# Reordering VectorE's side work in the first layer, and sliding means on GpSimd in the second, in a two-layer hybrid transformer block

## The chip, the cores and the metric

The kernel runs on one core of one Trainium2 chip. The metric is the device time of one execution in microseconds (us). A core has TensorE (PE, with its weight loads listed as PEld), VectorE (DVE), ScalarE (ACT), GpSimd (POOL) and SyncE (SP, here only the issuer of DMAs). Each engine works through its own instruction stream in order, and streams meet only at semaphores, so an instruction that waits holds up all that stands behind it on its engine.

## What is computed

Two layers over x of 512 tokens x 1024 channels, fp32. Each layer projects the normed x with w_in into the inputs of four mixers of 256 channels, joins them with w_out, adds a cross attention to a memory of 256 rows, and adds a gated feed-forward part.

```python
h = rmsnorm(x, norm_mix[l])
ua, cq, ckv, kr, qc, kc, vc, ud = jnp.split(h @ w_in[l], IN_SPLITS, axis=-1)
ya = conformer_conv(ua, ...)        # 31 causal taps on each of 256 channels
yb = mla(cq, ckv, kr, ..., cos, sin, positions)      # rope; mask from positions
yc = diff_attention(qc, kc, vc, positions, rel_bias, ...)
yd = multiscale_pool(ud, ...)       # sliding means over 2, 4, 8, 16 tokens
x = x + jnp.concatenate([ya, yb, yc, yd], axis=-1) @ w_out[l]
x = x + memory_cross_attention(rmsnorm(x, norm_xa[l]), mem, ...)
x = x + conv_glu_ffn(rmsnorm(x, norm_ffn[l]), ...)
...
cos, sin = jnp.cos(ang), jnp.sin(ang)     # ang = positions * inv_freq
win = cs[:, 1:, g] - cs[:, lo, g]         # cs: running sum of ud; then / cnt, - ud
```

## The kernel before

**Weights.** Activations lie channels first: 8 tiles of 128 channels x 512 tokens. Every weight matrix streams from memory in chunks of 128 output columns (`raw`, 128x1024). ScalarE rounds a chunk to its upper part (`hi(n)`, L506, writes `wh`), VectorE subtracts that from `raw` for the lower part (`lo(n)`, L862, writes `wl`), and TensorE multiplies three times for each of 8 tiles (L1355, L1357, L1358). So `lo(n)` must be done before the first matmuls of chunk n need it. There are two slots for weights and two G banks for results; VectorE's `scaled(n)` (L888) evicts chunk n times the row `rbc`, which holds the inverse root mean square of each token.

**The first layer's start.** w_in is 15 chunks, n = 0 to 14. While TensorE works on chunks 0 and 1, the sums of squares are finished: ScalarE takes a root (L515), VectorE inverts it (`inverse("stat_mix")`, L878, tile `thin`), TensorE spreads it over the partitions (`row_of`, L1409), ScalarE copies it to `rbc` (L520), and VectorE's first `scaled(0)` and then `lo(2)` follow. Beside the chunks the first layer computes things the second reuses: indicator tiles for the relative bias (`indicators`, L960 on VectorE, L539 on ScalarE, summed by TensorE's L1423), the rotary angles (`reduce_angles`, L1010 to L1020, whose sine ScalarE takes for `rope`), four causal mask tiles (`mask_tile`, L1025), and the memory rows times their inverse root (`memf` x `mroot`).

**The loop over n.** VectorE's order is written out by hand: for n = 0 to 11 `scaled(n)`, `lo(n + 2)`, and then side work, among it `latents` (L915 to L922), `pool_window` (L934 to L949, the sliding means, tiles `psa`, `psb` into `ud`) and `convolve(count)`, which takes the next `count` of the 62 depthwise taps (L902 the first of each half, L904 the rest; tile `acc`) from a list. A table in the code gives the count for each n. After the loop come the four `qm` products (L1080, `uq` x `rope`), then chunks 12 to 14, then `split_mem` (L1086, lower part of the memory rows).

**Attention.** In steps t = 0 to 19 TensorE alternates the chunks of wk and wv (n = 15 + t) with scores: L1521 for the differential heads, L1529 for the rotary heads (mla), transposes L1543, values L1554. VectorE's step t holds negatives (L1109: scores plus bias or mask from PSUM, with the row minimum), the rest of the taps, `lo(16 + t)`, inverse sums (L1116) and scalings of probabilities (L1169, L1170, L1182). TensorE's scores of a step go into PSUM banks that the negatives have to have read. TensorE's L1388 is any other small product (uq, k, pool, statistics).

**GpSimd.** It accumulates squares (L485) at the layers' ends, zeroes two paddings (L458, L459), and later in the layer takes the lower parts of some wv chunks (L472) and casts (L466).

Of the kernel before, what the change touches and what calls it, by code (L numbers as in the profile page):

```python
# [25 lines left out]
ALU = mybir.AluOpType  # L26
AX = mybir.AxisListType

P = 128
D = 1024  # L30
S = 512
# [5 lines left out]
PPAD = 15  # L37
# [31 lines left out]
CCOLS = {}  # L69
# [103 lines left out]
def block_program(nc, xT, memT, pos, const, vecs, small, w_first, w_main, w_up, w_down, w_last, out):  # L173
    with ExitStack() as ctx:
# [120 lines left out]
        def v(name, j=0, w=1):  # L295
# [20 lines left out]
            "w_load0", "w_load1", "w_hi", "w_lo", "half_of_w_hi", "half_of_w_lo", "g_full", "g_freed_by_dve",  # L316
            "g_freed_by_act", "v_full", "v_freed_by_dve", "v_freed_by_act", "dve_steps",             "memf_in", "cross_maxima", "root_of_stat", "root_inverted", "gate_out", "pads_zeroed", "glu_done",
            "cq_squared", "mem_hi", "mem_lo", "x_parts_used", "conv_done", "centred", "centred_squared",
# [22 lines left out]
        def layer_program(layer):  # L341

            own, prev = layer_sems[layer], layer_sems[layer - 1] if layer else None
            (w_load0, w_load1, w_hi, w_lo, half_hi, half_lo, g_full, g_dve, g_act, v_full, v_dve, v_act,
             dve_steps, memf_in, xmax, root, root_inv, gate_out, pads, glu_done, cq_sq, m_hi, m_lo,
             a_used, acc_done, cent, cent_sq, silu, ud_done, y_hi, y_lo, lam_in, s_full, s_seen, e_done,
# [105 lines left out]

            def gpsimd(pool):
                if first:
                    pool.memset(lf[:], 0.0).then_inc(tab_zero, 1)
                    pool.memset(rel_rows[:], 0.0).then_inc(tab_zero, 1)
                    pool.memset(rope[0:64, :], 1.0)
                pool.memset(conv_in[:, :, 0:CPAD], 0.0).then_inc(pads, 1)  # L458
                pool.memset(ud[:, :, 0:PPAD], 0.0).then_inc(pads, 1)  # L459

                def upper(n):
# [24 lines left out]


                for n in POOL_LO:
                    if n in POOL_HI:
                        upper(n)  # L490
                    lower(n)
# [363 lines left out]
            def vector(dve):  # L855
# [172 lines left out]
                if first:  # L1028
                    tables()
                    indicators(0)  # L1030
                    lo(0)
                    for i in range(2):
                        split_x(i, 0, c("g0", i))
                    indicators(1)
                    for i in range(2, KT):
                        split_x(i, 0, c("g0", i))
                    lo(1)
                    indicators(2)
                for n in range(12):
                    if n == 0:  # L1040
# [5 lines left out]
                    lo(n + 2)  # L1046
                    if first and 4 <= n < 8:
                        reduce_angles(n - 4)
                    if first and n == 10:
                        dve.wait_ge(mem_root, 1)  # L1050
                        step(dve.reciprocal(mroot[:], mroot[:]))
                    if n == 9:
                        latents()
                    if n in (9, 10):
                        pool_window(n - 9)
                    if n in (1, 3):
# [17 lines left out]
                    if n >= 2 and first:  # L1074
                        convolve({2: 3, 3: 3, 4: 3, 5: 8, 6: 4, 7: 4, 8: 4, 9: 2, 10: 3, 11: 0}[n])
                    elif n >= 2:
                        convolve({2: 3, 3: 3, 4: 5, 5: 5, 6: 5, 7: 5, 8: 8, 9: 1, 10: 1, 11: 1}[n])

                for h in range(4):
                    dve.tensor_tensor(qm(h), v_wait(f"uq{h}"), rope[:], ALU.mult).then_inc(v_dve, 1)  # L1080
                    convolve((1 if h < 3 else 0) if first else (2 if h < 3 else 12))

# [6 lines left out]
                if first:  # L1089
                    indicators(14)  # L1090
                    for k in range(KT):
                        dve.tensor_tensor(memf[:, k, :], memf[:, k, :], mroot[:], ALU.mult).then_inc(mem_scaled, 1)
                    for i in range(4):
                        mask_tile(i)
                    convolve(4)
                scaled(12, places[12])
                if first:
                    indicators(15)
                lo(14)
                convolve(3)  # L1100
                scaled(13, places[13])
                lo(N_WK)
                for k in range(KT - 1):
                    split_mem(k)
                def negatives(kind, u, m, dst, add, scale):

                    k = u if kind == "mla" else 16 + 2 * u + m
                    dve.wait_ge(s_full, MAP_AT[kind, u, m] + 1)
                    dve.tensor_tensor_reduce(dst, SC[m], add, -scale, 3e38, ALU.add, ALU.min,  # L1109
                                             mins[:, k:k + 1]).then_inc(s_seen, 1)  # L1110
# [37 lines left out]
                for t in range(STEPS):  # L1148
# [6 lines left out]
                    if t == 0:  # L1155
# [4 lines left out]
                                                      ALU.subtract, ALU.subtract))  # L1160
                        convolve(len(taps) - 9 if first else len(taps))
                    if 1 <= t < 4:
                        convolve(3)
                    if 1 <= t < 17:
# [13 lines left out]
                    if 2 <= t < 18:  # L1178
                        u = t - 2
                        e = ering[:, u % RING, :]  # L1180
                        inverse_sums("mla", u, slice(u, u + 1))
                        dve.tensor_scalar(e, e, rec[:, u:u + 1], None, ALU.mult).then_inc(scaled_in, 1)  # L1182
                    if t in (1, 2):
                        i = t - 1
# [715 lines left out]
```

## Time and profile before

| | us |
|---|---|
| median of 3 runs | 1639.1 (1638.87 to 1641.92) |
| the profiled execution | 1634.98 |
| span of its profile | 1633.2 |
| TensorE busy | 1580.6 |
| VectorE busy | 1018.3 |
| ScalarE busy | 730.5 |
| GpSimd busy | 140.1 |

The times are of executions on one core. The span is that of the instructions in the profiled execution; 1.8 us of its own time lie around it. Busy time is summed over the span, and an engine that is busy part of the time may still be the one waited for in a given stretch, which the waits and the timelines tell.

### The profile page before, as it was taken

The numbers are of one execution on the slowest core, as the hardware profiler recorded it, in microseconds if no ns is written. First come the engines' busy times: TensorE is split into PE (matmuls) and PEld (weight loads), VectorE is DVE, ScalarE is ACT, GpSimd is POOL, SyncE is SP. The second block draws the span as 40 slices with busy tenths as digits, with TensorE's granted clock in tenths as the row PEclk, the third lists the DMA queues.
The fourth block names the chain that finished last, engine by engine and source line by source line (L and its number), as shares of the span: only waits on it lengthen the run. The fifth ranks groups of instructions, "written<-read, shape, count | busy, mean of one in ns | idle before, by whom it ended". The sixth has DMA issues, their size and how long they took to land.

```text
span 1633.2 us, 21919 instructions
## 1 busy us (share of the span) xinstructions
PE 1580.6 (97%) x7934; PEld 1233.4 (76%) x7934; DVE 1018.3 (62%) x1583; ACT 730.5 (45%) x1137; POOL 140.1 (9%) x96
## 2 busy tenths in 40 slices
PE   7999899999999999999999999999999999999997
PEld 4764577787688888888788577768768888888886
DVE  6796876443447736745768987644344773674574
ACT  6785567432444423423452266743244441442342
POOL 0000024120020000000020002422003000000002
PEclk9997899999999999999999899999999999999999
DMA  5232332122023222222242133212202322222222
GB/s 203 99 110 72 110 117 78 52 91 90 21 83 103 103 91 98 95 94 100 77 164 100 55 105 109 98 52 91 90 13 90 103 90 97 97 99 95 93 87 91
DMA packets 45438, 151.31 MB, mean 93 GB/s; under 512 B 5040, under 2 KB 5296, under 8 KB 44720
## 3 DMA queue, kind: packets, MB, share of 16 engines
q1 hardware_dynamic: 45360, 150.24, 26.8%
q8 instruction: 53, 0.87, 0.2%
q14 instruction: 25, 0.20, 0.0%
HBM read 142.88 MB, written 7.34 MB: 92 GB/s over the span
## 4 chain that ended last, share of the span: by engine, by line
PE 90%; DVE 6%; ACT 2%; issue 1%; DMA 0%; DVEq 0%; SPq 0%; ACTq 0%
PE psum L1355 25%; PE psum L1358 24%; PE psum L1357 24%; PE psum L1388 4%; PE psum L1543 2%; PE psum L1554 2%; PE psum L1521 2%; PE psum L1529 2%; DVE acc L904 1%; PE psum L1423 1%; PE psum L1397 1%; DVE wl L862 1%; PE psum L1409 1%; ACT wh L506 1%; PE psum L1676 1%
## 5 line engine op out<-in xcount | busy, mean ns | idle before, releaser
L506 ACT ACTIVATE wh<-raw 128x1024 fp32r<-128x1024 f32 x226 | 239.4, 1059 | 569.3 <-PE psum L1358 557.8
L1355 PE MATMUL psum<-a_hi,wh 128*128 128x512 f32 x1072 | 423.2, 395 | 0.9 <-DVE a_lo L927 0.8
L1358 PE MATMUL psum<-a_hi,wl 128*128 128x512 f32 x1072 | 417.5, 389 | 0.0
L1357 PE MATMUL psum<-a_lo,wh 128*128 128x512 f32 x1072 | 417.3, 389 | 0.0
L862 DVE TENSOR_TENSOR wl<-raw,wh 128x1024 fp32r<-128x1024 f32 x222 | 271.9, 1225 | 126.4 <-ACT wh L506 126.2
L1355 PE MATMUL psum<-b_hi,wh 128*128 128x512 f32 x608 | 241.6, 397 | 8.2 <-DVE x_sb L1233 4.4
L1355 PEld LDWEIGHTS psum<-a_hi,wh 128*128 128x128 f32 x1072 | 201.4, 188 | 50.5 <-issue 5.4
L1358 PE MATMUL psum<-b_hi,wl 128*128 128x512 f32 x608 | 238.1, 392 | 0.0
L1357 PE MATMUL psum<-b_lo,wh 128*128 128x512 f32 x608 | 238.0, 391 | 0.0
L1358 PEld LDWEIGHTS psum<-a_hi,wl 128*128 128x128 f32 x1072 | 201.2, 188 | 42.3
L1357 PEld LDWEIGHTS psum<-a_lo,wh 128*128 128x128 f32 x1072 | 201.5, 188 | 41.9 <-issue 1.2
L1233 DVE TENSOR_TENSOR x_sb<-x_sb,psum 128x512 f32<-128x512 f32 (+1 forms) x80 | 54.9, 687 | 175.1 <-PE psum L1358 175.1
L1355 PEld LDWEIGHTS psum<-b_hi,wh 128*128 128x128 f32 x608 | 114.9, 189 | 37.8 <-issue 6.5
L1357 PEld LDWEIGHTS psum<-b_lo,wh 128*128 128x128 f32 x608 | 115.0, 189 | 24.2 <-issue 1.0
L1358 PEld LDWEIGHTS psum<-b_hi,wl 128*128 128x128 f32 x608 | 114.8, 189 | 24.4
L888 DVE TENSOR_TENSOR up<-psum,rbc 128x512 f32<-128x512 f32 x88 | 60.9, 692 | 89.1 <-PE psum L1358 84.4
L904 DVE SCALAR_TENSOR_TENSOR acc<-conv_in,vec,acc 128x512 f32<-128x512 f32 x120 | 90.1, 750 | 3.5
L1355 PE MATMUL psum<-mems,wh 128*128 128x256 f32 x256 | 81.8, 319 | 7.1 <-DVE wl L862 7.1
L472 POOL TENSOR_TENSOR wl<-raw,wh 128x1024 fp32r<-128x1024 f32 x20 | 47.9, 2397 | 390.7 <-ACT wh L506 389.4
L485 POOL TENSOR_TENSOR ssum<-ssum,sqx 128x512 f32<-128x512 f32 x41 | 69.8, 1702 | 133.7 <-ACT sqx L529 133.7
L1357 PE MATMUL psum<-mems,wh 128*128 128x256 f32 x256 | 73.0, 285 | 0.0
L1358 PE MATMUL psum<-mems,wl 128*128 128x256 f32 x256 | 73.0, 285 | 0.0
(212 smaller groups left out, 1883.1 us busy)
## 6 DMA issues: line engine op xcount, KB each, us to landing
raw<-in_w_main SPq DMA_DIRECT2D x106, 512.0 KB, 3.2
raw<-in_w_up SPq DMA_DIRECT2D x88, 512.0 KB, 3.2
raw<-in_w_down SPq DMA_DIRECT2D x32, 512.0 KB, 3.2
raw<-in_w_last SPq DMA_DIRECT2D x16, 384.0 KB, 2.9
bias_scratch<-ptr SPq DMA_DIRECT2D x16, 256.0 KB, 3.4
bias<-bias_scratch SPq DMA_DIRECT2D x16, 256.0 KB, 3.8
sw<-in_small SPq DMA_DIRECT2D x2, 1152.0 KB, 6.2
raw<-in_w_first SPq DMA_DIRECT2D x4, 512.0 KB, 4.6
```

Source lines behind the costliest of these rows:

```text
L472: pool.tensor_tensor(wl[:, slot(n % 2)].rearrange("p k m -> p (k m)"), raw[:, slot(n % 2), :], wh[:, slot(n % 2)].rearrange("p k m -> p (k ...
L485: pool.tensor_tensor(ssum[:], ssum[:], sqx[:, k % 2, :], ALU.add).then_inc(ss_in, 1)
L506: act.activation(wh[:, slot(b)].rearrange("p k m -> p (k m)")[:, 0:width], raw[:, slot(b), 0:width], ACT.Copy).then_inc(w_hi, 1)
L862: dve.tensor_tensor(wl[:, slot(b)].rearrange("p k m -> p (k m)"), raw[:, slot(b), :], wh[:, slot(b)].rearrange("p k m -> p (k m)").bitcast ...
L888: dve.tensor_tensor(dst, G[slot(b)], rbc[:], ALU.mult).then_inc(g_dve, 1)
L904: ins = dve.scalar_tensor_tensor(acc[:, i, :], win, w, acc[:, i, :], ALU.mult, ALU.add)
L1233: dve.tensor_tensor(x_sb[:, at, :], x_sb[:, at, :], G[slot(b)].rearrange("p (o s) -> p o s", o=1), ALU.add).then_inc(g_dve, 1)
L1355: pe.matmul(out_ap, wh[:, slot(b), k, :], his[:, k, :], start=((begin or first) and i == 0), stop=False)
L1357: pe.matmul(out_ap, wh[:, slot(b), k, :], los[:, k, :], start=False, stop=False)
L1358: last = pe.matmul(out_ap, wl[:, slot(b), k, :], his[:, k, :], start=False, stop=(end and i == len(tiles) - 1))
L1388: last = pe.matmul(ps[rows, cols], lhs, rhs, start=(i == 0), stop=(i == len(pairs) - 1))
L1521: pe.matmul(SC[m], qk[rows, h // 2, qb * P:qb * P + P], qk[rows, 2 + h // 2, :], start=True, stop=True).then_inc(s_full, 1)
```

## The change

In the **first layer** VectorE's instructions stay the same in kind and number and change places. The nine instructions of the angles and the four masks, which stood in the loop (n = 4 to 7) and behind the memory scaling, stand ahead of the loop. `pool_window(1)` stands behind the `qm` products, not at n = 10. The 62 taps are dealt out anew: more in the loop and around chunks 12 to 14, fewer in attention. In the **second layer** both `pool_window` move to GpSimd as `window_sums` and `window_differences`, ahead of its other work there, and VectorE's taps are dealt out anew too. GpSimd waits for the same evictions (`g_dve` 8 and 9) as VectorE's version, and TensorE waits for `ud_done` as before.

```diff
             def gpsimd(pool):
+                def window_sums(i):
+                    pool.wait_ge(g_dve, 8 + i)
+                    u = ud[:, i, :]
+                    step(pool.tensor_tensor(psa[:, 0:526], u[:, 1:527], u[:, 0:526], ALU.add))
+                    if i == 0:
+                        step(pool.tensor_tensor(psb[64:P, 0:524], psa[64:P, 2:526], psa[64:P, 0:524], ALU.add))
+                    else:
+                        step(pool.tensor_tensor(psb[:, 0:524], psa[:, 2:526], psa[:, 0:524], ALU.add))
+                        step(pool.tensor_tensor(psa[:, 0:520], psb[:, 4:524], psb[:, 0:520], ALU.add))
+                        step(pool.tensor_tensor(psb[64:P, 0:512], psa[64:P, 8:520], psa[64:P, 0:512], ALU.add))
+                def window_differences(i):
...
+                    for rows, win, o in wins:
...
+                        pool.tensor_tensor(win[rows, o:o + 16], win[rows, o:o + 16], inv16, ALU.mult)
+                        step(pool.tensor_scalar(win[rows, o + 16:o + S], win[rows, o + 16:o + S], invw, None,
+                                                ALU.mult))
+                        pool.tensor_tensor(u[rows, PPAD:PPAD + S], win[rows, o:o + S], u[rows, PPAD:PPAD + S],
+                                           ALU.subtract).then_inc(ud_done, 1)
+                if not first:
+                    pool.wait_ge(pads, 2)
+                    for i in range(2):
+                        window_sums(i)
+                        window_differences(i)
...
             def vector(dve):
...
                     lo(1)
                     indicators(2)
+                    for i in range(4):
+                        reduce_angles(i)
+                    for i in range(4):
+                        mask_tile(i)
...
-                    if first and 4 <= n < 8:
-                        reduce_angles(n - 4)
...
-                    if n in (9, 10):
-                        pool_window(n - 9)
+                    if first and n == 9:
+                        pool_window(0)
...
-                        convolve({2: 3, 3: 3, 4: 3, 5: 8, 6: 4, 7: 4, 8: 4, 9: 2, 10: 3, 11: 0}[n])
+                        convolve({2: 3, 3: 4, 4: 5, 5: 9, 6: 5, 7: 5, 8: 6, 9: 1, 10: 1, 11: 0}[n])
                     elif n >= 2:
-                        convolve({2: 3, 3: 3, 4: 5, 5: 5, 6: 5, 7: 5, 8: 8, 9: 1, 10: 1, 11: 1}[n])
+                        convolve({2: 2, 3: 2, 8: 7, 9: 2, 10: 3, 11: 3}.get(n, 4))
...
-                    convolve((1 if h < 3 else 0) if first else (2 if h < 3 else 12))
+                    convolve(0 if first else (2 if h < 3 else 16))
...
+                    pool_window(1)
                     for k in range(KT):
...
-                    for i in range(4):
-                        mask_tile(i)
-                    convolve(4)
+                    convolve(1)
...
-                convolve(3)
+                convolve(6 if first else 3)
...
                     split_mem(k)
+                    if first and k in (0, 2, 4):
+                        convolve(1)
...
-                        convolve(len(taps) - 9 if first else len(taps))
-                    if 1 <= t < 4:
-                        convolve(3)
+                        convolve(0 if first else len(taps))
...
                         dve.tensor_scalar(e, e, rec[:, u:u + 1], None, ALU.mult).then_inc(scaled_in, 1)
+                    if first and t < 4:
+                        convolve(4 if t == 0 else 3)
```

The order in which each engine's instructions stand shows three places. The rows are line, operation, output and inputs with their shape; line numbers of the changed kernel are 37 higher at L862 (`lo`) and L904 (taps), 40 higher at L1109.

VectorE at the first layer's start, from `lo(1)` on, before:

```order
L862 TENSOR_TENSOR wl<-raw,wh 128x1024
L960 TENSOR_SCALAR ind_a<-posf,cst 128x512 x6
L878 RECIPROCAL thin<-thin 128x4
L888 TENSOR_TENSOR sqx<-psum,rbc 128x512
L862 TENSOR_TENSOR wl<-raw,wh 128x1024
```

And changed:

```order
L899 TENSOR_TENSOR wl<-raw,wh 128x1024
L997 TENSOR_SCALAR ind_a<-posf,cst 128x512 x6
L1047 TENSOR_SCALAR rtmp<-posf,cst 64x512
L1048 TENSOR_SCALAR turns<-rtmp,cst 64x512
L1050 TENSOR_SCALAR turns<-turns 64x512
L1051 TENSOR_SCALAR turns<-turns 64x512
L1054 SCALAR_TENSOR_TENSOR rtmp<-turns,rtmp 64x512 x3
L1056 TENSOR_SCALAR turns<-rtmp,cst 64x512
L1057 TENSOR_SCALAR turns<-turns,cst 64x512
L1062 TENSOR_SCALAR mask<-posf 128x512 x4
L915 RECIPROCAL thin<-thin 128x4
L925 TENSOR_TENSOR sqx<-psum,rbc 128x512
```

Thirteen instructions stand between the indicators and the reciprocal `thin`.

VectorE in the first layer's attention, from the eviction of chunk 14 (`vct`) through t = 0 into t = 1, before:

```order
L888 TENSOR_TENSOR vct<-psum,rbc 128x512
L1159 SCALAR_TENSOR_TENSOR lam<-lam,vec 128x1
L904 SCALAR_TENSOR_TENSOR acc<-conv_in,vec,acc 128x512 x9
L862 TENSOR_TENSOR wl<-raw,wh 128x1024
L1109 ISA dring,mins<-psum,bias_98 128x512
L1109 ISA mins 128x1
L1109 ISA dring,mins<-psum,bias_98 128x512
L1109 ISA mins 128x1
L904 SCALAR_TENSOR_TENSOR acc<-conv_in,vec,acc 128x512 x3
L1116 RECIPROCAL rec<-sums 128x2
L1169 TENSOR_SCALAR dring<-dring,rec,lam 128x512
L1170 SCALAR_TENSOR_TENSOR dring<-dring,rec 128x512
```

And changed:

```order
L925 TENSOR_TENSOR vct<-psum,rbc 128x512
L1199 SCALAR_TENSOR_TENSOR lam<-lam,vec 128x1
L899 TENSOR_TENSOR wl<-raw,wh 128x1024
L941 SCALAR_TENSOR_TENSOR acc<-conv_in,vec,acc 128x512 x4
L1149 ISA dring,mins<-psum,bias_98 128x512
L1149 ISA mins 128x1
L1149 ISA dring,mins<-psum,bias_98 128x512
L1149 ISA mins 128x1
L1156 RECIPROCAL rec<-sums 128x2
L1207 TENSOR_SCALAR dring<-dring,rec,lam 128x512
L1208 SCALAR_TENSOR_TENSOR dring<-dring,rec 128x512
```

Nine taps ahead of `lo(16)` are gone and four stand behind it; the three taps of t = 1 stand later in their step, behind its `lo`, and so in t = 2 and 3.

GpSimd at the second layer's start, before:

```order
L458 MEMSET conv_in 128x2x30
L459 MEMSET ud 128x2x15
L472 TENSOR_TENSOR wl<-raw,wh 128x1024 x2
L466 CAST wh<-raw 128x1024
L472 TENSOR_TENSOR wl<-raw,wh 128x1024
```

And changed:

```order
L461 MEMSET ud 128x2x15
L468 TENSOR_TENSOR psa<-ud 128x526
L470 TENSOR_TENSOR psb<-psa 64x524
L486 TENSOR_TENSOR psa<-psa,cst 64x16
L487 TENSOR_SCALAR psa<-psa,cst 64x496
L489 TENSOR_TENSOR ud<-psa,ud 64x512
L486 TENSOR_TENSOR psb<-psb,cst 64x16
L487 TENSOR_SCALAR psb<-psb,cst 64x496
L489 TENSOR_TENSOR ud<-psb,ud 64x512
L468 TENSOR_TENSOR psa<-ud 128x526
L472 TENSOR_TENSOR psb<-psa 128x524
L473 TENSOR_TENSOR psa<-psb 128x520
```

Eighteen instructions stand between the memset and the lower parts `wl`; twelve are shown (the memset and eleven of them).

## Rows read from the trace of the kernel before

**Rows 1.** Page of the profile: TensorE's busy time, share of the span and instructions.

```profile
PE 1580.6 (97%) x7934; PEld 1233.4 (76%) x7934; DVE 1018.3 (62%) x1583; ACT 730.5 (45%) x1137; POOL 140.1 (9%) x96
```

**Rows 2.** Waits of TensorE, 0 to 200 us: releaser, total us, times.

```profile
PE psum L1355 <- DVE wl L862: 5.6, 1, 5.6
PE psum L1388 <- ACT km L616: 3.3, 1, 3.3
...
PE psum L1521 <- DVE mins L1109: 2.1, 2, 1.6
```

**Rows 3.** Waits of TensorE, 800 to 1050 us.

```profile
PE psum L1388 <- DVE qm L1080: 2.6, 1, 2.6
```

**Rows 4.** Timeline of VectorE, first layer: start us, us, operation, xcount, [idle before <- releaser].

```profile
28.30 2.82 DVE L960 TENSOR_SCALAR ind_a<-posf,cst 128x512 bf16<-128x512 f32 x6
33.22 0.18 DVE L878 RECIPROCAL thin<-thin 128x4 f32<-128x4 f32 x1 [2.10 <-ACT thin L515]
...
60.64 0.49 DVE L1010 TENSOR_SCALAR rtmp<-posf,cst 64x512 f32<-64x512 f32 x1
...
81.63 2.13 DVE L1017 SCALAR_TENSOR_TENSOR rtmp<-turns,rtmp 64x512 f32<-64x512 f32 x3
...
139.77 1.67 DVE L1025 TENSOR_SCALAR mask<-posf 128x512 bf16<-128x512 f32 x4
```

**Rows 5.** Timeline of TensorE near 33 us, the same columns.

```profile
33.60 1.05 PE L1409 MATMUL psum<-cst,thin 128*128 128x128 f32 x8
```

**Rows 6.** Stretches of 1 us: us, PE, PEld, DVE, ACT, POOL busy, PEclk, DMA share, GB/s.

```profile
174.00:175.00 1.00, 0.00 (x0) 0.00 (x0) 0.96 (x2) 0.15 (x1) 0.00 (x0) 0.71 0.08 33
...
181.00:182.00 1.00, 1.00 (x8) 0.76 (x6) 1.00 (x4) 0.00 (x0) 0.00 (x0) 0.87 0.00 0
...
932.00:933.00 1.00, 1.00 (x4) 0.34 (x3) 0.96 (x2) 0.59 (x1) 0.00 (x0) 0.91 0.00 0
```

**Rows 7.** Timeline of VectorE, first layer's attention.

```profile
168.09 7.05 DVE L904 SCALAR_TENSOR_TENSOR acc<-conv_in,vec,acc 128x512 f32<-128x512 f32 x9
...
198.11 0.68 DVE L1109 CUSTOM_DVE_ANT_0 ering<-psum,mask 128x512 f32<-128x512 f32 x1
...
200.45 0.68 DVE L1109 CUSTOM_DVE_ANT_0 dring<-psum,ssum 128x512 f32<-128x512 f32 x1
```

**Rows 8.** Timeline of TensorE, first layer's attention.

```profile
176.46 0.58 PE L1355 MATMUL psum<-mems,wh 128*128 128x256 f32 x1 [5.62 <-DVE wl L862]
...
181.97 0.68 PE L1355 MATMUL psum<-mems,wh 128*128 128x256 f32 x1
...
198.85 1.13 PE L1521 MATMUL psum<-qk 32*128 32x512 f32 x4 [0.47 <-DVE mins L1109]
...
202.86 1.02 PE L1529 MATMUL psum<-km,qm 128*128 128x512 f32 x2
```

**Rows 9.** Timeline of ScalarE, first layer's attention.

```profile
174.85 1.06 ACT L506 ACTIVATE wh<-raw 128x1024 fp32r<-128x1024 f32 x1 [5.77 <-DMA raw<-in_w_main]
```

**Rows 10.** Timeline of VectorE while GpSimd adds, 822 to 837 us.

```profile
823.35 1.87 DVE L927 SCALAR_TENSOR_TENSOR a_lo<-x_sb,vec,a_hi 128x512 fp32r<-128x512 f32 x1
...
835.58 0.74 DVE L927 SCALAR_TENSOR_TENSOR a_lo<-x_sb,vec,a_hi 128x512 fp32r<-128x512 f32 x1
```

**Rows 11.** Timeline of GpSimd in the same stretch.

```profile
823.38 1.29 POOL L485 TENSOR_TENSOR ssum<-ssum,sqx 128x512 f32<-128x512 f32 x1 [2.19 <-ACT sqx L529]
```

**Rows 12.** Timeline of VectorE, second layer.

```profile
906.88 0.71 DVE L934 TENSOR_TENSOR psa<-ud 128x526 f32<-128x526 f32 x1
...
910.48 0.75 DVE L904 SCALAR_TENSOR_TENSOR acc<-conv_in,vec,acc 128x512 f32<-128x512 f32 x1
...
921.35 0.69 DVE L1080 TENSOR_TENSOR qm<-psum,rope 128x512 f32<-128x512 f32 x1
...
956.76 3.12 DVE L904 SCALAR_TENSOR_TENSOR acc<-conv_in,vec,acc 128x512 f32<-128x512 f32 x4
```

## Prediction before the changed kernel's time was seen

> **What bounds the kernel.** I read the page first, where TensorE is to be seen busy for 97% of the span [rows 1]. A change to side work can then only close a gap of TensorE or open one, so the next view is the list of TensorE's waits in the two stretches in question. In the first layer it stands 5.6 us once for VectorE's lower part L862, 3.3 us for ScalarE's `km`, and 2.1 us in two pieces for negatives L1109 [rows 2]. In the second it stands 2.6 us once for VectorE's `qm` [rows 3]. The timelines of VectorE then give the place and duration of each moved piece, and the stretches of one microsecond show the clock after such a gap.
>
> The clock counts here. TensorE stood still for the 5.6 us before it resumed at 176.46 [rows 8]; its granted clock fell to 0.71 within 174 to 175 and came back only in 181 to 182, at 0.87; after the second layer's 2.6 us gap, which the `qm` of 921.35 ended [rows 12], it came back in 932 to 933, at 0.91 [rows 6]. Between those slices it was at the lower of its two levels, 1.2 GHz. So a gap of this size costs its length and half of the work behind it for some microseconds. Behind the first gap that is 176.46 to about 181.2, 4.7 us.
>
> **1. The first layer's start.** Before, the indicators end at 28.30 + 2.82 = 31.1, and the reciprocal starts at 33.22, after 2.10 us of waiting for ScalarE's root [rows 4]. Into this place come nine instructions of the angles and four masks. Six of the nine are TENSOR_SCALARs, each 0.49 at most; the three others take 2.13 together [rows 4]. That is 5.07; I count 5.1 us, between 4.9 and 5.3. The four masks take 1.67 [rows 4]. The reciprocal starts at 31.1 + 5.1 + 1.7 = 37.9 instead of 33.2, 4.6 us late: of 6.8 us only 2.1 lie in VectorE's idle time. TensorE's `row_of` began at 33.60 [rows 5], 0.2 us behind the reciprocal's end at 33.40, and TensorE was at work until then, so it has some 0.3 us of slack. It will stand for 4.3 us in a place where it did not stand before. Later stalls don't give this back, since ScalarE's `km` and the chunks wait for TensorE's own results and move along. The gap is in size between the 5.6 and the 2.6 that were followed by the low clock. I add half of some 4 us of dense work, 2.0. **Term 1: +6.3**, from 4.3 (no loss of clock) to 7.5 (low for 5 us, 0.7 later still). What the moved pieces leave behind in the loop, and the taps put there, cost nothing: `lo(n)` stays ahead of the taps in each turn and the sum of work in the loop hardly changes. `pool_window(1)`, behind the `qm` products, goes into room that masks and taps give up. What both cost without that cover is their own length, about 5 us for `pool_window(1)`.
>
> **2. The first layer's attention.** TensorE's 5.6 us gap ends with `lo(16)`, and nine taps stand ahead of that, 168.09 to 175.14 [rows 7], 0.788 each from start to start. But the gain isn't simply those 5.6: with them gone TensorE is released by what VectorE does next. So I follow the chain to where the two versions are again alike. Four steps later TensorE's scores L1521 at 198.85 [rows 8] wait for the negatives that VectorE starts at 198.11 [rows 7]. Ahead of those stand 18 taps (9 in t = 0, 3 in each of t = 1 to 3) and, changed, 10 (4, 3 and 3; those of t = 3 now stand behind). That is 8 x 0.788 = 6.3, less 0.3 by which three taps between the pieces of `split_mem` may start it later: 6.0. TensorE can follow, because its idle time from 170 to 199 is 5.6 + 2.1 = 7.7 [rows 2]. The next release is the scores L1529 at 202.86 [rows 8], behind the negatives of t = 4 (first of two at 200.45, the second done at 201.7) [rows 7]; ahead of them stand 18 and 13 taps, 5 x 0.788 - 0.3 = 3.6, so these are done at 198.1, and L1529 can move forward by about 4.7. Between 4.7 and 6.0 I take 5.3. **Term 2: -5.3**, from -6.3 to -4.0 (a shorter gap that is left somewhere and costs clock). ScalarE's upper part for chunk 17 had waited for a load until 174.85 [rows 9]; with 1.06 for that and some 1.2 for `lo(17)` chunk 17's matmuls may begin at 177.3 and not at 181.97 [rows 8]. From 181.97 to the scores at 198.85 lie 16.9 us, 2.1 of them idle [rows 2]; from 177.3 the other 14.8 end at 192.1, before the 192.85 that a gain of 6.0 asks for. The load doesn't bind, by 0.7 us.
>
> **3. The second layer.** VectorE loses two `pool_window`: 906.88 to 910.48 [rows 12], 3.6 us, and a second with two more full-width additions of 0.71, 5.0: 8.6 us. It gets 2, 3, 3 taps for n = 9, 10, 11 instead of 1, 1, 1 and 4 for n = 7, 7 for n = 8 instead of 5 and 8. For n = 7 to 11 that is 19 taps instead of 16, 3 x 0.788 = 2.4 more. In n = 2 to 6 it gets 16 instead of 21, of which I let 1.1 us arrive at `scaled(7)` as an earlier start; the rest becomes idle time there. What GpSimd's work costs VectorE, no row shows directly. The nearest: VectorE's L927 takes 0.74 alone and 1.87 when GpSimd's L485, itself 1.29, starts 0.03 behind it [rows 10, 11], as if it gave way for 1.1 of the 1.3 us. If every full-width addition on GpSimd (ten, counted at 0.95) and every scaling (four at 0.35) take so much from VectorE, that is 9.5 + 1.4 = 10.9, less about 1.5 that falls on VectorE's evictions from PSUM and its waits: 9.4. The bounds are 0 (nothing is taken) and 15.3 (GpSimd's whole durations, ten at 1.3 and four at 0.57 from L485's rate, L904's work standing still for it). With 9.4 the first `qm` starts at 921.35 - 8.6 + 9.4 + 2.4 - 1.1 = 923.4 instead of 921.35 [rows 12], 2 us later, and TensorE's 2.6 us gap [rows 3] grows by 1.8. The 16 instead of 12 taps behind the last `qm` hide in 2 us of VectorE's idle time and the second G bank. In t = 0 two of four taps are gone, 2 x 0.78 of a piece of 3.12 [rows 12] that TensorE waited for: -1.5. **Term 3: +0.3**, from -1 to +2.5.
>
> That a VectorE instruction is stopped rather than slowed is also what the Trainium skill says (SBUF — State Buffer, "Who interferes with whom"): one with two SBUF inputs contends with a GpSimd instruction that reads SBUF, and the second to start is blocked for the whole of the first. By that rule every tap that meets an addition would wait for its whole length, which makes the 15.3 of my bound and not the 9.4; the 1.87 against 0.74 + 1.29 = 2.03 [rows 10, 11] lies near it.
>
> **The sum.** 6.3 - 5.3 + 0.3 = +1.3 us. The profiled execution took 1634.98, so the changed one would take 1636.3 beside it; the median of the runs is 1639.1, and on it the forecast is **1640.4**. A measurement of this kernel can tell about 0.2%, 3.3 us, from no change: below 1635.8 is faster, above 1642.4 slower.
>
> **Rivals.**
>
> A. GpSimd takes next to nothing from VectorE. Then the second layer's first `qm` comes 7 us earlier, TensorE's gap of 2.6 goes, with it half the low-clock work after 922, about 3 us (1.5 and more because the uq products there run sparse), and 1.5 in t = 0: -7.1. Sum 6.3 - 5.3 - 7.1 = -6.1, **1633.0**. For it: VectorE's evictions read PSUM. Against it: L927's 1.87 [rows 10]. Chance 0.17.
>
> B. On the other side: GpSimd's instructions hold VectorE for their whole length, 15.3. Then `lo(11)` is late as well, which stands behind taps slowed in n = 8 and 9; as soon as VectorE is over 5 us late there, TensorE's gemm of chunk 11 stalls, for about 2 us, and part of the clock is lost for the next 4. With the `qm` gap grown by 2 more and the 1.5 of t = 0 against it the second layer costs +4.8. Sum 6.3 - 5.3 + 4.8 = +5.8, **1644.9**. For it: 1.87 is near 0.74 + 1.29. Against it: GpSimd's halves of 64 channels should be no longer than L485, and evictions stay free. Chance 0.20.
>
> C. The attention's gain doesn't come: with the nine taps gone ScalarE's upper part or the chunk's load at 174.85 [rows 9], after 5.77 us of waiting, is what releases TensorE, or the next step's negatives. Then 1 to 2 of 5.3 remain, **1644.4**. Against it are the 0.7 us that part 2 leaves. Chance 0.08.
>
> That the change doesn't do what it says is ruled out by the order of the instructions, and I give it nothing. The rest, 0.05, is a start that costs less (no loss of clock, 1638.4 and below).
>
> **How the numbers follow.** The forecast has 0.50, its own range 1637 to 1644: its terms' bounds don't add up at one side at once. The range reaches to A at 1633.0 and past B at 1644.9: 1633.0 to 1645.5. Faster: A and a small part of the forecast and the rest, 0.17 + 0.06 = 0.23. Slower: B 0.18, C 0.07, the upper edge of the forecast 0.08: 0.33. Same: 0.44.
>
> **What would show it.** Right: a gap of about 4.3 us of TensorE ahead of `row_of` at 33.6, released by VectorE's reciprocal, and a granted clock below 1 from there to about 42; no gap at 170.8; the distance from the first layer's gemm of chunk 15 to those scores shorter by 5 to 6; taps of the second layer's n = 7 to 9 at a mean well over 0.75; the wait for `qm` at 3 to 5 us. Wrong: no gap at 33.6 (term 1 falls, and with it the whole sign); second-layer taps at 0.75 beside GpSimd's additions (A); a wait for `lo(11)` there (B); a gap of over 2 us before 177 (C).

## The result, and the profile after

The changed kernel takes 1632.93 us (median of 5 runs, 1631.58 to 1633.14) against 1639.15 for the kernel before in the same session: a ratio of 0.9959, 95% interval 0.9946 to 0.9971, 6.2 us faster. A later session gave 0.9973 (0.9963 to 0.9984), with medians of 1632.53 and 1637.62, 5.1 us. The forecast was 1640.4, slightly slower; the time lies just below its range.

Executions of one kernel here spread by 7 to 8 us: 17 of the kernel before in one session run from 1634.41 to 1641.73. Differences of 2 us between two single traces therefore mean little unless the rows that make them are shown. The profiled execution of the changed kernel spans 1631.1 us, only 2.1 below that of before, because the one of before was among its fastest.

The page of the changed kernel, engine by engine (busy us, share, instructions); it answers [rows 1]:

```profile
PE 1580.3 (97%) x7934; PEld 1236.5 (76%) x7934; DVE 1009.3 (62%) x1565; ACT 729.4 (45%) x1137; POOL 166.7 (10%) x114
```

GpSimd gained 27 us. The 9 us that VectorE has less can't be put down to the change: a second trace of the changed kernel shows VectorE busy for 1022.7 us, and the two differ in L964, with 33.4 us in one and 46.9 in the other. TensorE's waits in 0 to 200 us, which answer [rows 2] (releaser: total us, times, longest):

```profile
PE psum L1569 <- DVE mins L1149: 4.8, 3, 2.2
PE psum L1449 <- DVE thin L915: 4.4, 1, 4.4
PE psum L1428 <- ACT km L653: 3.3, 1, 3.3
```

and in 800 to 1050 us, which answer [rows 3]:

```profile
PE psum L1428 <- DVE qm L1119: 1.0, 1, 1.0
...
PE psum L1395 <- DVE wl L899: 0.4, 1, 0.4
```

The 4.4 us for the reciprocal are new, as forecast. The 5.6 us for `lo(16)` are gone, and 4.8 us for the rotary heads' scores stand in its place. In the second layer the gap for `qm` is 1.0 us, not the 4.4 of the forecast. The start, on VectorE and on TensorE (start, us, operation, [idle before]), which answers [rows 4, 5]:

```profile
36.01 1.67 DVE L1062 TENSOR_SCALAR mask<-posf 128x512 bf16<-128x512 f32 x4
37.59 0.17 DVE L915 RECIPROCAL thin<-thin 128x4 f32<-128x4 f32 x1
```

```profile
37.82 1.99 PE L1449 MATMUL psum<-cst,thin 128*128 128x128 f32 x8 [4.40 <-DVE thin L915]
```

`row_of` took 1.05 us before and takes 1.99, at the lower clock. The uq products of the second layer on TensorE in the changed kernel:

```profile
921.57 8.79 PE L1428 MATMUL psum<-cq,sw 128*128 128x512 f32 x16
930.45 1.04 PE L1428 MATMUL psum<-ckv,sw 128*64 128x512 f32 x2
932.52 2.83 PE L1428 MATMUL psum<-ckv,sw 128*64 128x512 f32 x6 [1.03 <-DVE qm L1119]
935.28 1.99 PE L1538 MATMUL psum<-sw,ckv 128*128 128x256 f32 x8
```

and in the kernel before:

```profile
915.24 4.30 PE L1388 MATMUL psum<-cq,sw 128*128 128x512 f32 x8
922.10 8.09 PE L1388 MATMUL psum<-cq,sw 128*128 128x512 f32 x8 [2.56 <-DVE qm L1080]
930.11 4.69 PE L1388 MATMUL psum<-ckv,sw 128*64 128x512 f32 x8
934.74 1.99 PE L1498 MATMUL psum<-sw,ckv 128*128 128x256 f32 x8
```

This is the main reading. Before, eight of the sixteen products take 4.30 us and the eight behind the 2.56 us gap take 8.09. In the changed kernel there is no gap in the midst of them and all sixteen take 8.79. The small gap was worth 2.6 us itself, and the low clock behind it (922 to 932) 3.8 more in these products alone. From the first of the sixteen to the next group behind the `ckv` products (L1498, changed L1538) it is 19.50 us before and 13.71 changed, 5.8 less, although a gap of 1.03 is left.

### The profile page after: what moved, and what is told of

The parts are those of the page before. It is cut to its first block, busy times and chain, and to the rows that moved or that the text cites. A ratio compares the mean times of both kernels' runs of the same rounds, so it can differ in the third digit from the quotient of the medians.

```text
span 1631.1 us, 21918 instructions
## 1 busy us (share of the span) xinstructions
PE 1580.3 (97%) x7934; PEld 1236.5 (76%) x7934; DVE 1009.3 (62%) x1565; ACT 729.4 (45%) x1137; POOL 166.7 (10%) x114
## 4 chain that ended last, share of the span: by engine, by line
PE 91%; DVE 5%; ACT 2%; issue 1%; DMA 1%; SPq 0%; DVEq 0%; ACTq 0%
PE psum L1395 25%; PE psum L1397 25%; PE psum L1398 25%; PE psum L1428 4%; PE psum L1583 2%; PE psum L1594 2%; PE psum L1561 2%; PE psum L1569 2%; PE psum L1463 1%; PE psum L1437 1%; PE psum L1449 1%; DVE wl L899 1%; ACT wh L543 1%; DVE acc L941 1%; PE psum L1716 1%
## 5 line engine op out<-in xcount | busy, mean ns | idle before, releaser
L941 DVE SCALAR_TENSOR_TENSOR acc<-conv_in,vec,acc 128x512 f32<-128x512 f32 x120 | 95.6, 797 | 3.4
L517 POOL TENSOR_TENSOR ssum<-ssum,sqx 128x512 f32<-128x512 f32 x41 | 73.1, 1784 | 128.7 <-ACT sqx L566 128.7
L514 POOL COPY ssum<-sqx 128x512 f32<-128x512 f32 x6 | 4.3, 719 | 720.3 <-ACT sqx L566 720.3
```

Source lines behind the costliest of these rows:

```text
L517: pool.tensor_tensor(ssum[:], ssum[:], sqx[:, k % 2, :], ALU.add).then_inc(ss_in, 1)
L941: ins = dve.scalar_tensor_tensor(acc[:, i, :], win, w, acc[:, i, :], ALU.mult, ALU.add)
```

## Experiments

Nine more kernels were run, and each of the two again. In the tables "lost" is the span times (1 - mean granted clock) of each execution, averaged, and "rest" the span times the clock: what the lower clock cost, roughly, and the time without it. It is rough because half of the time in which TensorE stood idle at the low clock counts as lost too. The last digit of the clock is worth 1.6 us in one execution, so only means over many are used.

**1. The kernel before again, and its spread.**

> The kernel before, profiled a second time. Theory N: TensorE loses microseconds to the lower clock in stretches that no gap stands ahead of (in the trace of before 317 to 321 and 1096 to 1099, in the changed one 99 to 106, 321 to 324 and 898 to 904), and where these fall differs between executions; then this trace shows one or two such stretches more than the first, and a span of 1636 to 1640 instead of 1633.2, with the same gaps of TensorE to 0.1 us. Rival: such stretches are tied to places of the program; then they stand at 317 and 1096 again and the span is 1633 again.

Measured: 1638.3 us, ratio 1.0 (0.9989 to 1.0011); this profiled execution spans 1635.3. TensorE's gaps are those of the first trace to 0.1 us in the second layer (2.56 and 1.52). Low clock stood again near 317 and 1098, at the same places of the program: for those the rival holds. The expectation is wrong that no gap stands ahead of them: in both traces TensorE waits 2.19 us for VectorE's `x_sb` just before each. In the thirteen traces of all kernels the low clock followed the second of these gaps nine times and was absent four times. In this trace low clock also stood where the first trace has none, at 94 to 98 and, behind the 1.52 us gap, at 961 to 965, while one stretch of the first trace was absent (191 to 194). One-microsecond windows of it (PE, PEld, DVE, ACT, POOL busy, PEclk, DMA share, GB/s):

```profile
96.00:97.00 1.00, 1.00 (x4) 0.81 (x3) 1.00 (x4) 0.98 (x4) 0.00 (x0) 0.50 0.00 0
962.00:963.00 1.00, 1.00 (x6) 1.00 (x6) 0.96 (x6) 0.00 (x0) 0.00 (x0) 0.50 0.66 184
```

So the clock can be low at 96 although TensorE was busy with chunks for 50 us before. Part is bound to places, part differs from execution to execution, and what TensorE waits for is the same each time, though not always for as long (negatives 3.5 us in all instead of 2.1 in the first layer's attention). That the number of slow matmuls of one and the same kernel changes from run to run is also stated by the Trainium skill (TensorE: Matmul & The Clock Gate, "Part 1: The HAM clock gate"), there for the slow matmuls at a kernel's start. These two traces agree that it changes, and show it in the midst of the kernel.

**2. Taking the change apart.** The start alone (`start_only`, against the kernel before), then each layer alone:

```diff
                     lo(1)
                     indicators(2)
+                    for i in range(4):
+                        reduce_angles(i)
+                    for i in range(4):
+                        mask_tile(i)
...
-                    if first and 4 <= n < 8:
-                        reduce_angles(n - 4)
...
-                    for i in range(4):
-                        mask_tile(i)
                     convolve(4)
```

> The kernel before with the angles and masks alone moved ahead of the reciprocal, taps and all else as before. Term 1 of the prediction: TensorE idle 4.4 us ahead of the product that spreads the inverse root, 1.2 to 2 us of clock lost behind it; the median 5.5 to 6.5 us above that of before. Rival: the delay is given back later (the 5.6 us gap of attention or the wait for km gets shorter by it); then the median is within 2 us of before.

Measured: 1646.77 us, ratio 1.0052 (1.0037 to 1.0067), 8.1 above before. TensorE's gap is 4.39 us, and the attention's 5.62 and the 3.34 for `km` stand in this trace unchanged: nothing is given back. At the next indicator sums TensorE is 6.7 us later than before, 7.0 with the 0.3 by which this execution had started earlier; the remaining 1.1 of the medians is inside the interval. The 8.1 lie above the 5.5 to 6.5 expected; the interval, 6.1 to 11, just reaches them. The rival is refuted.

> All changes of the first layer, second layer as before. If the first layer's sum on record (+1.0) is right, the median is 0.5 to 1.5 above before. The trace of the changed kernel was 3.1 us later at the end of the first layer's early attention, 3.2 of it clock lost in 99 to 106; if that stretch belongs to the change, +3 to +4. If the first layer is what made the change faster, it is 3 or more below before.

`first_only` is the changed kernel with the second layer's table, `pool_window` calls and `qm` counts put back. Measured: 1639.8 us, ratio 1.0009 (0.9999 to 1.0018), 1.1 above before. With `start_only` at +8.1, the rest of the first layer, the attention mainly, gives 7.0.

> Only the second layer's change: sliding means on GpSimd and its taps. Theory S: it gives 7 us, as the 2.6 us gap for qm and the low clock of 10 us behind it go, and 1.5 us in the first step of attention; the median is 6.5 to 8.5 us below before (about 1631.5). The record's term 3 has +0.3. GpSimd's additions slow the taps of n = 8 to about 1.3 us each in either case.

`second_only` is the complement: the first layer put back. Measured: 1633.71 us, ratio 0.9970 (0.9958 to 0.9982), 5.0 below before, less than theory S had. The whole gain of the change is here. But the trace shows another way to it than theory S: the gap for `qm` was 2.40 us and not gone, and the clock was low behind it from 922 to 932:

```profile
921.64 8.08 PE L1425 MATMUL psum<-cq,sw 128*128 128x512 f32 x8 [2.40 <-DVE qm L1117]
```

Only the 1.52 us of attention's first `lo` were gone, down to 0.4, and with it the stretch near 1097. What GpSimd does to VectorE is to be read in VectorE's timeline of this kernel:

```profile
894.73 1.39 DVE L899 TENSOR_TENSOR wl<-raw,wh 128x1024 fp32r<-128x1024 f32 x1
896.04 0.23 DVE L915 RECIPROCAL thin<-thin 128x4 f32<-128x4 f32 x2
896.20 8.69 DVE L941 SCALAR_TENSOR_TENSOR acc<-conv_in,vec,acc 128x512 f32<-128x512 f32 x7
904.92 0.69 DVE L925 TENSOR_TENSOR qk<-psum,rbc 128x512 f32<-128x512 f32 x1
905.53 1.59 DVE L899 TENSOR_TENSOR wl<-raw,wh 128x1024 fp32r<-128x1024 f32 x1
```

and in GpSimd's groups of the same kernel (busy us, mean ns | idle before):

```profile
L487 POOL TENSOR_SCALAR psb<-psb,cst 64x496 f32<-64x496 f32 x2 | 4.0, 2024 | 0.2
...
L486 POOL TENSOR_TENSOR psb<-psb,cst 64x16 f32<-64x16 f32 x2 | 1.7, 826 | 0.1
```

Seven taps take 8.69 us instead of 5.5, `lo` up to 1.92 instead of 1.22; the evictions from PSUM keep their 0.69. Summed over n = 7 to 10 VectorE loses 7.0 us, while GpSimd is busy for 25. Both lose. A scaling of 64x496 takes GpSimd 2.0 us, where VectorE's L949 scales and subtracts as much in 0.72 (908.65 in the trace of before), and a product of 16 columns takes it 0.8, where VectorE's own takes 0.17.

**3. What in the second layer gives the gain.** First the two taps of t = 0 alone (`t0_only`, against the kernel before):

```diff
-                    convolve((1 if h < 3 else 0) if first else (2 if h < 3 else 12))
+                    convolve((1 if h < 3 else 0) if first else (2 if h < 3 else 14))
```

> The kernel before with one edit: in the second layer two of the four taps ahead of the first lower part of attention are taken behind the last qm product (14 instead of 12). Theory T: of the 5.0 us that the second layer's change gained, most lies here: the 1.52 us gap for that lower part goes, and with it the low clock that followed it in one of two traces of before (961 to 965) and the stretch near 1097; median 3 to 5 below before, the qm gap 2.56 as before. Theory G (the sliding means' move carries the gain): only the 1.5 us of the gap, median 1 to 2 below.

Measured: 1636.3 us, ratio 0.9984 (0.9975 to 0.9993), 2.1 below before. The gap for `qm` is 2.56 as before and the 1.52 us are gone. This lies just above theory G's 1 to 2 and below theory T's range: the two taps explain about half of the 5.0, not most of it. This trace differs from that of before in the same things as the trace of `second_only`: the 1.52 us and the low clock near 1097 are gone, the low clock behind the `qm` gap stays. So what gave `second_only` the other 2.9 us is not to be seen in its one trace, and stays open.

Then the means on GpSimd alone (`gpsimd_only`, here against `second_only`):

```diff
-                        convolve({2: 2, 3: 2, 8: 7, 9: 2, 10: 3, 11: 3}.get(n, 4))
+                        convolve({2: 3, 3: 3, 4: 5, 5: 5, 6: 5, 7: 5, 8: 8, 9: 1, 10: 1, 11: 1}[n])
...
-                    convolve((1 if h < 3 else 0) if first else (2 if h < 3 else 16))
+                    convolve((1 if h < 3 else 0) if first else (2 if h < 3 else 12))
```

> The kernel before with the second layer's sliding means on GpSimd and VectorE's taps as before. By VectorE's sums in the trace of the second layer's change (7.0 us lost to GpSimd against 8.6 removed, three taps fewer ahead of the first qm than there, one later start) the first qm comes some 3 us earlier than there: its gap falls from 2.40 to 0 to 1 us and the low clock of 922 to 932 may go with it; the gap of 1.52 in attention stays. Theory G: median 5 to 8 below before. Theory T, or if the low clock stays although the gap is gone: median 1 to 3 below.

Measured: 1633.28 us, ratio 0.9965 (0.9952 to 0.9978), 5.1 below before (by the interval 3.6 to 7.9), with fewer taps ahead of the first `qm` and the 1.52 us gap still there. Its waits of TensorE in 800 to 1050 us name no `qm`:

```profile
PE psum L1392 <- DVE wl L899: 1.9, 2, 1.5
PE psum L1392 <- DVE b_lo L1315: 0.6, 1, 0.6
```

The uq products run without a gap and at full clock:

```profile
917.98 8.52 PE L1425 MATMUL psum<-cq,sw 128*128 128x512 f32 x16
...
930.28 1.99 PE L1535 MATMUL psum<-sw,ckv 128*128 128x256 f32 x8
```

That is 12.30 us for what took 19.50 before, 7.2 less, and it is theory G. In this trace the clock was low at 894 to 901, ahead of the products, which might have helped to close the gap; `best`, below, has the same taps up to the first `qm`, no such stretch, and the same 12.30. So moving the means is worth 5 us by itself and moving two taps 2 us; `second_only` gets 5.0 from both together; it lays three more taps ahead of the first `qm`, and its trace keeps the gap that the means' move alone closes.

And `second_only` with GpSimd's sums and differences left out (`no_window_work`), so that the pooled output is not computed:

```diff
+                    for rows in (slice(0, 64), slice(64, P)):
+                        pool.tensor_tensor(u[rows, PPAD:PPAD + 1], u[rows, PPAD:PPAD + 1],
+                                           u[rows, PPAD:PPAD + 1], ALU.add).then_inc(ud_done, 1)
```

> As the second layer's change alone, but GpSimd leaves out the sliding means (four additions of one column stand for them, so the pooled output is not computed): it shows what GpSimd's work costs VectorE. If it costs the 7.0 us read from the trace, the taps and lower parts of n = 7 to 10 are back at 0.75 and 1.22, the first qm comes 7 us earlier, no gap for qm is left, and the median is 4 to 8 below that of the second layer's change (5.0 below before). If GpSimd's cost is covered anyway, the median is that of the second layer's change within 1 us.

Measured: 1629.87 us, ratio 0.9957 (0.9941 to 0.9973), 8.5 below before and 3.6 below `second_only`. VectorE's seven taps are back at their price:

```profile
897.36 5.44 DVE L923 SCALAR_TENSOR_TENSOR acc<-conv_in,vec,acc 128x512 f32<-128x512 f32 x7
...
910.97 1.23 DVE L881 TENSOR_TENSOR wl<-raw,wh 128x1024 fp32r<-128x1024 f32 x1 [0.39 <-ACT wh L525]
...
919.90 0.69 DVE L1099 TENSOR_TENSOR qm<-psum,rope 128x512 f32<-128x512 f32 x1
```

So the 7.0 us are GpSimd's doing. But the first `qm` did not come 7 us earlier. TensorE of this trace ran 1.2 us later than that of `second_only` ahead of the second layer, and against it `qm` came 1.0 + 1.2 = 2.2 us earlier; the other 5 us became idle time, in which VectorE waits for TensorE and ScalarE. A gap of 1.03 us was left, for a later `qm`, and no low clock behind it.

**4. A better version, and the changed kernel again.**

`late_angles`, against the changed kernel:

```diff
                     indicators(2)
-                    for i in range(4):
-                        reduce_angles(i)
...
+                    if first and 4 <= n < 8:
+                        reduce_angles(n - 4)
...
-                        convolve({2: 3, 3: 4, 4: 5, 5: 9, 6: 5, 7: 5, 8: 6, 9: 1, 10: 1, 11: 0}[n])
+                        convolve({2: 3, 3: 4, 4: 6, 5: 8, 6: 4, 7: 4, 8: 6, 9: 1, 10: 1, 11: 0}[n])
...
-                    convolve(1)
+                    convolve(3)
```

> The changed kernel with the nine angle instructions back in the loop (n = 4 to 7) and two taps moved with them; the four masks stay ahead of the reciprocal, where VectorE waited 2.10 us and they take 1.67. Term 1 of the record says that the angles alone cost the changed kernel its 4.4 us gap and 1.2 to 2 us of clock: median 5 to 7 below the changed kernel, about 1626.5. Rival: the gap comes back elsewhere (lo late in the loop, where nine instructions are back): within 2 us of the changed kernel.

Measured: 1630.57 us, ratio 0.9949 (0.9937 to 0.9962), 7.8 below before. The gap of 4.40 at the start is gone and none came in its place, so the masks alone fit VectorE's idle time. Against the changed kernel's two medians the gain is about 2 us, not 5 to 7, and by the ratios 1.6 to 4. By the table below the rest is 3.8 lower than the changed kernel's, and what the clock took is not lower. So of "an angle gap costs its length and its clock" this pair shows the length only. The clock's part it leaves open: `start_only`, with the same gap, lost 4.2 us more to the clock than before.

> The changed kernel once more, on the chip and beside the runs of the two kernels below. The two layers alone gave +1.1 and -5.0 us against before, -3.9 together; the changed kernel itself -6.2. Theory P (the parts add, the rest is where the clock happened to fall in five executions): median 3 to 5.5 below before here. Rival I (the layers interact: the low clock that falls ahead of the uq products, as in 898 to 904 of the changed kernel's trace, gives VectorE the time to be ready, so that the gap of 2.4 us and the 10 us of low clock behind it don't come): median 6 to 8 below before again, and the trace shows the stretch near 900 and none at 925.

Measured: ratio 0.9973 (0.9963 to 0.9984), 1632.53 against 1637.62, 5.1 below before by the medians and 4.4 by the ratio. That is theory P: the layers' +1.1 and -5.0 make -3.9. Of the rival one thing is seen too: in both traces of the changed kernel the clock was low near 900 and the gap for `qm` was 1.03, as in that of `late_angles`, which has the same second layer, against 2.40 in the single trace of `second_only` without such a stretch. Its twelve times lie in two groups, seven from 1630.3 to 1632.8 and five from 1635.1 to 1636.5, which may be these two cases; that wasn't tested.

`best` is `late_angles` with the second layer's taps in the loop as before and 2, 2, 2, 14 behind the `qm` products; `best_late_taps` has 0, 0, 0, 20 there.

> Angles back in the loop, masks ahead of the reciprocal; second layer with sliding means on GpSimd, the loop's taps as before and two taps of t = 0 moved behind the last qm product. Parts measured apart: second layer -5.7 (GpSimd with taps as before) and -2.6 (the two taps) against -5.0 for the changed kernel's version, so 1 to 3 us below the version with late angles (8 below before): 1627 to 1630, 9 to 12 below before. Rival: with the 2.4 us gap gone already in most executions the extra taps cost nothing, and the median is that of the late-angles version within 1 us.

> As the kernel before this one in the list, with no taps between the four qm products of the second layer (0, 0, 0, 20 instead of 2, 2, 2, 14). In the traces where the first gap for qm is gone another of 1.03 us is left, for a later qm of VectorE's. If the taps between them cause it, it goes: 1.0 us less. If it is the product's own way through VectorE, or if 20 taps in a row make the next eviction late, the median is the same or up to 2 above.

Measured: `best` 1624.01 us, ratio 0.9914 (0.9900 to 0.9928), 13.6 below before and 8.5 below the changed kernel of the same session. All sixteen uq products and what follows them, in its trace:

```profile
911.21 8.51 PE L1428 MATMUL psum<-cq,sw 128*128 128x512 f32 x16
919.65 3.93 PE L1428 MATMUL psum<-ckv,sw 128*64 128x512 f32 x8
```

No gap for any `qm` is left; one of 1.18 us for a `lo` stands earlier, at 903, without low clock behind it. It beats the 9 to 12 that the parts had promised, and no stretch of low clock near 890 to 905 stands in its trace. `best_late_taps` took 1625.53, ratio 0.9927 (0.9908 to 0.9946): no gain over `best` can be told, and the twenty taps in a row brought a gap of 1.80 us for a later `lo`, at 936.69, with 3.4 us of low clock behind it.

**The two shares.** From all executions, in us:

| kernel | executions | mean span | lost | rest |
|---|---|---|---|---|
| before (first session of these) | 26 | 1637.0 | 30.3 | 1606.7 |
| before (second session) | 17 | 1636.6 | 29.6 | 1607.0 |
| before (last session) | 17 | 1636.3 | 29.4 | 1606.9 |
| start_only | 6 | 1644.7 | 34.5 | 1610.2 |
| first_only | 12 | 1638.5 | 29.4 | 1609.2 |
| second_only | 9 | 1631.7 | 26.3 | 1605.4 |
| t0_only | 11 | 1633.7 | 28.1 | 1605.6 |
| gpsimd_only | 6 | 1631.0 | 25.3 | 1605.7 |
| no_window_work | 6 | 1629.0 | 23.9 | 1605.1 |
| late_angles | 5 | 1628.1 | 24.4 | 1603.7 |
| changed, again | 12 | 1631.6 | 24.1 | 1607.5 |
| best | 6 | 1622.3 | 20.3 | 1602.1 |
| best_late_taps | 6 | 1624.2 | 20.9 | 1603.4 |

By this split the changed kernel loses 5.3 us less to the lower clock, and its rest is 0.6 above before. That does not mean that TensorE waits no less. Counted directly, as span less busy time, TensorE is idle for 52.6 and 53.9 us in the two traces of before and for 50.8 and 50.1 in the two of the changed kernel; the difference is in 800 to 1050 us, with 5.2 us in both of the former and 2.4 in both of the latter. Of the 4.0 us between the mean spans of these traces 2.8 are idle time and 1.2 busy time. So the gain is both, less waiting and less low clock, and how the 5 to 6 us of the medians divide is not settled by two traces each.

## Why the prediction was wrong

**The views and the waits were read rightly.** TensorE's gaps sat where the first part put them, and the order of the change showed what would stand ahead of each.

**Term 1 (+6.3) held.** The gap was forecast at 4.3 and measured 4.40. Up to the next indicator sums TensorE was 6.25 us later in the changed kernel (41.91 - 35.97, plus 0.31 by which this execution had started earlier), and 6.3 to 7.0 in the three other traces with that start. The edit alone cost 8.1 by the medians, with an interval from 6.1 to 11.

**Term 2 (-5.3) held.** From chunk 15's first matmul to the scores that the part followed it is 33.48 us before (165.37 to 198.85) and 29.07 changed (172.92 to 201.99), and 32.98 and 27.67 in the second traces: 4.4 and 5.3 less. The chunk's first matmul before, and both ends changed:

```profile
165.37 0.39 PE L1355 MATMUL psum<-mems,wh 128*128 128x256 f32 x1
```

```profile
172.92 0.39 PE L1395 MATMUL psum<-mems,wh 128*128 128x256 f32 x1
...
201.99 0.70 PE L1561 MATMUL psum<-qk 32*128 32x512 f32 x2
```

By the medians `first_only` less `start_only` is -7.0, over all that the first layer's change does behind the start, with some 3 us of uncertainty. The 5.6 us gap went, and the next bound was the negatives that the part named, L1529 behind those (4.8 us in three waits, where 2.1 were before). Chunk 17's load never released TensorE; rival C fell. The first layer's sum, +1.0, met a measured +1.1.

**Term 3 (+0.3) failed**; measured is -5.0. Two steps of it:

- "so much from VectorE, that is 9.5 + 1.4 = 10.9, less about 1.5 [...]: 9.4". The runs show 7.0. It was taken from one row in which GpSimd's L485 met L927 for almost its whole length; over the means GpSimd gives way as well, and a quarter of its 25 us reaches VectorE. GpSimd's own time was mis-sized too: 24.7 us where the bound had 15.3, as the scalings took 1.5 to 2.0 us each instead of 0.57 and the four products of 16 columns, 3.3 us, were not in the sum. With 7.0 the sum of that part gives 921.0 for the first `qm`, and 920.90 was measured. So the gap for `qm` did not grow by 1.8 us; it shrank to 2.40 or to 1.03.
- "TensorE's 2.6 us gap grows by 1.8": this took the gap as the whole price of the place. The first part had said that a gap costs its length and half of the work behind it, and the sum did not apply that to the two gaps of the second layer. Six traces have a `qm` gap of 2.37 to 2.56 us, and all six have 10 to 14 us of low clock behind it, some 5 us of loss; the seven others have 1.04 or none, and in none of them was the clock low during the uq products. From the first uq product to the group behind `ckv` the six take 19.4 to 20.9 us, the four with a gap of 1.03 or 1.04 take 13.7, and the three with none 12.1 to 12.3. The place is worth 5.8 to 7.2 us, and in `no_window_work` a `qm` 2.2 us earlier was enough to go from one case to the other.

**The rivals.** A gave 1633.0, by luck: its time came about without its mechanism, as GpSimd does take 7.0 us from VectorE. What it had and term 3 lacked was the clock behind the `qm` gap. Its "first `qm` comes 7 us earlier" failed in `no_window_work`, where even without GpSimd's work it came 2.2 earlier. B fell with the 15.3: no `lo(11)` was late. The rule cited there, of an instruction blocked for the whole of the other (the Trainium skill, SBUF — State Buffer, "Who interferes with whom"), agrees in kind: evictions with one SBUF operand keep 0.69 us, taps with two go from 0.79 to 1.24 us on the mean. As a price for a whole run of instructions it came out at 7.0, half of the 15.3 that I made of it. Part of the waiting falls on GpSimd, whose products of 16 columns went from 0.22 to as much as 1.09 us; how it divides was not measured.

**The scale.** Forecast and measured were set against a median of 3 runs and a profiled execution 4 us below it. The spread of this kernel, 8 us between executions, is wider than the whole sum; it should have stood in the range.

## What to carry to other kernels

Price a gap of the matmul engine together with the clock behind it, and do this for every gap that an edit may close as well as for those it opens: here closing 2.6 us was worth 7.2 in the traces. When work moves to an engine that holds up the one it is taken from, expect a fraction of its busy time (here 7.0 of 24.7 us), not all or nothing, and then look where the receiving chain has idle time, since only the part ahead of the next hand-over counts. And fill an idle stretch ahead of a hand-over only with what fits: 1.7 us of masks were free where 5.1 us of angles cost 4.4.

## What the runs showed that I had not expected

- TensorE's clock was at 0.50 near 96 and near 900 us in traces in which it had been busy for tens of microseconds; each such stretch costs 1.7 to 3.4 us and comes in some executions only. Why it comes is open.
- A stretch of low clock ahead of a hand-over can pay for itself: near 900 it lost 3.4 us and, it seems, shrank the gap for `qm` from 2.40 to 1.03, between which lie 5.7 us. This is argued from the changed kernel's two traces against one of `second_only`, and not tested; in `first_only`, with the second layer as before, such a stretch stood at 895 to 901 and the gap was still 2.37.
- GpSimd takes 0.55 to 1.09 us for a product of 16 columns beside VectorE's taps and 0.22 at 912.50 in the changed kernel's trace, where it meets none.
- Gaps of 1.5 to 2.2 us were followed by low clock in some traces only: the 1.52 us one in one of five, the 2.19 near 1093 in nine of thirteen. Those of 2.4 to 2.6 for `qm` were in all six.
